# Convolution inputs: one 512-column product for the high part of the weights, and an add of the two halves of the bank

## The edit

The high and low rows now lie side by side in one tile, `hT2`. The high part of the weights meets both in one matmul of 512 columns that fills the whole bank: its first half holds the sum with `hTh`, its second half the product with `hTl`. The product of the low part of the weights still adds to the first half. ACT copies the second half into SBUF (`low_part`), DVE adds it to the first half into an SBUF tile `xs` and releases the bank there, and the five tap operations read `xs` instead of the bank. SiLU waits for a new signal `conv_done`. `high` changes places with the rows, and the two signals per guest and sixth load become one each.

```diff
-        hTl = view(slot_at[3], KD, TT * P, dt=F32R)
-        high = view(slot_at[3] + 2048, HIGHS, COLS, dt=F32R)
+        hT2 = view(slot_at[3], 2, KD, TT * P, dt=F32R)
+        hTh, hTl = (hT2[:, i] for i in range(2))
+        high = view(r_h, HIGHS, COLS, dt=F32R)
...
-        hTh = view(r_h, KD, TT * P, dt=F32R)
...
+        xs = view(r_w + 1536, 2, TT * P)
+        low_part = view(r_xn, 2, TT * P)
...
-                                pe.matmul(o, wh[:, i, :], hTh[:, k, :], start=(k == 0), stop=False)
-                                pe.matmul(o, wh[:, i, :], hTl[:, k, :], start=False, stop=False)
+                                pe.matmul(bank(ph, "x", c), wh[:, i, :], hT2[:, :, k, :],
+                                          start=(k == 0), stop=False)
                                 ins = pe.matmul(o, wl[:, i, :], hTh[:, k, :], start=False, stop=(k == KD - 1))
...
+                    if c < CT:
+                        act.wait_ge(*full(ph, "x", c))
+                        if c >= 2:
+                            act.wait_ge(*out_of(ph, "x", c - 2))
+                        nc.scalar.activation(low_part[:, c % 2, :], bank(ph, "x", c)[:, TT * P:2 * TT * P], ACT.Copy
+                                             ).then_inc(*part_out.up(ph))
                     e = c - 1
                     if 0 <= e < CT:
-                        act.wait_ge(*out_of(ph, "x", e))
+                        act.wait_ge(*conv_done.at(ph, e + 1))
...
-                    x_ = bank(ph, "x", c)[:, 0:TT * P]
+                    x_ = xs[:, c % 2, :]
...
-                    dve.wait_ge(*full(ph, "x", c))
+                    dve.wait_ge(*part_out.at(ph, c + 1))
+                    v.tensor_tensor(xs[:, c % 2, :], bank(ph, "x", c)[:, 0:TT * P], low_part[:, c % 2, :], ALU.add
+                                    ).then_inc(*drain(ph, "x", c))
+                    dve.wait_ge(*out_of(ph, "x", c))
...
-                    ins.then_inc(*drain(ph, "x", c))
+                    ins.then_inc(*conv_done.up(ph))
```

More of the change, by code:

```diff
@@ L461, in encoder @@
         quarter_used = sig("quarter_used", 6, 0)
-        guest_loaded = [sig(f"guest_loaded{e}", 1, 0, step=16) for e in range(2)]
-        sixth_loaded = [sig(f"sixth_loaded{e}", 1, 0, step=16) for e in range(2)]
+        guest_loaded = sig("guest_loaded", 2, 0, step=16)
+        sixth_loaded = sig("sixth_loaded", 2, 0, step=16)
         def in_layers(name, *how, **more):
@@ L488, in encoder @@
         u_ready = sig("u_ready", CT, 0)
+        part_out = sig("part_out", CT, 0)
+        conv_done = sig("conv_done", CT, 0)
         soft = sig("soft", 5, 0)
@@ L661, in load_guest @@
                     src = w_exp_gate[ds(l * EXPERTS + e, 1)].rearrange("a p f -> p (a f)")[:, SLOT - 2 * COLS:]
-                    sp.dma_start(guests[e].rearrange("p k f -> p (k f)"), src).then_inc(*guest_loaded[e].up(ph))
+                    sp.dma_start(guests[e].rearrange("p k f -> p (k f)"), src).then_inc(*guest_loaded.up(ph))
                 def load_sixth(e):
                     src = w_exp_gate[ds(l * EXPERTS + e, 1)].rearrange("a p f -> p (a f)")[:, 5 * COLS:6 * COLS]
-                    sp.dma_start(unused[e], src).then_inc(*sixth_loaded[e].up(ph))
+                    sp.dma_start(unused[e], src).then_inc(*sixth_loaded.up(ph))
                 def load_part(n, part, parts, signal=None):
@@ L1288, in first_pass @@
                                 pe.wait_ge(*tail_loaded[kind][k // 2].at(ph, 2))
+                            if j == 0 and kind == 0 and k == KD - 2:
+                                pe.wait_ge(*guest_loaded.at(ph, 2))
+                            if j == 0 and kind == 0 and k == 5:
+                                pe.wait_ge(*sixth_loaded.at(ph, 2))
                             for e in range(2):
[L1290 to L1293, removed]
                                 rows = (unused[e] if j == 0 and kind == 0 and k == 5
```

## The computation

```python
def ssd_mixer(z, xbc, dt_raw, conv_w, conv_b, dt_bias, a_log, d_skip, norm_g):
    b, s, _ = xbc.shape
    pad = SSM_CONV // 2
    u = lax.conv_general_dilated(xbc, conv_w.astype(xbc.dtype)[:, None, :], (1,), [(pad, pad)],
                                 dimension_numbers=("NWC", "WIO", "NWC"),
                                 feature_group_count=SSM_CONV_CH)
    u = jax.nn.silu(u + conv_b)
    ...

def reference(x, norm1_g, w_in, ...):
    for i in range(DEPTH):
        h = rms_norm(x, norm1_g[i])
        proj = h @ w_in[i]
        q, k, v, z, xbc, dt_raw, gate_a, gate_m = jnp.split(proj, SPLITS, axis=-1)
        ...
```

## Baseline

| what | value |
|---|---|
| median of three runs | 1746.02 us |
| the three runs | 1744.76, 1748.0, 1746.02 us |
| span of the profiled execution | 1742.8 us |
| PE busy over the span | 1694.6 us (97%) |
| DVE / ACT / POOL busy over the span | 713.3 / 685.1 / 668.0 us |
| one channel tile, start of L1999 to the next start, at 166.59 and 169.68 us | 3.09 us |
| start to start of the 256-column matmuls of L980 to L982, from 170.88 to 171.00 us | 0.12 us |
| the two transposes of L990 delay the next L980 (166.26 to 166.52 us instead of 0.12) | 0.14 us |
| 165 to 180 us: PE, DVE, ACT, POOL busy of 15.00 us | 15.00, 11.97, 8.79, 12.43 us |
| granted PE clock in all stretches read, 0 to 400 us | 1.00 |

### One profiled run, no edit

How to read it: one execution, slowest core, us unless ns; L and a number is a source line. 1 busy time by engine, 2 the same in 40 slices (tenths; PEclk the granted TensorE clock), 3 DMA queues, 4 the chain that set the end, 5 groups by cost and what they waited for, 6 DMA issues and landing times.

```text
span 1742.8 us, 23270 instructions
## 1 busy us (share of the span) xinstructions
PE 1694.6 (97%) x8975; PEld 1056.7 (61%) x8975; DVE 713.3 (41%) x1345; ACT 685.1 (39%) x1549; POOL 668.0 (38%) x536
## 2 busy tenths in 40 slices
PE   8999999999999999899999999999999999999997
PEld 6889877787434444343378898777864344443343
DVE  5728788524212212121276387865241212222122
ACT  5565787754211111111156567877541111111111
POOL 7888876894000000000077887768930000000000
PEclk9999999999999999999999999999999999999999
DMA  7554312667999999999954442227589999999997
GB/s 271 195 193 152 140 49 108 274 259 308 363 415 427 428 427 428 427 428 428 411 229 165 179 189 97 97 80 300 219 333 398 420 427 427 428 427 428 428 425 303
DMA packets 50707, 528.47 MB, mean 303 GB/s; under 512 B 5496, under 2 KB 8312, under 8 KB 20128
## 3 DMA queue, kind: packets, MB, share of 16 engines
q1 hardware_dynamic: 50560, 526.89, 74.2%
q0 software_dynamic: 32, 0.02, 0.0%
HBM read 525.82 MB, written 1.06 MB: 302 GB/s over the span
## 4 chain that ended last, share of the span: by engine, by line
PE 68%; DMA 9%; DVE 9%; SPq 5%; ACT 5%; issue 2%; POOL 1%; DVEq 0%; ACTq 0%
PE PS L1297 19%; PE PS L1325 10%; DMA view<-in_w_exp_down_dram 9%; PE PS L875 8%; PE PS L877 8%; PE PS L876 8%; SPq L678 5%; DVE view L2003 5%; PE PS L1237 2%; PE PS L1223 1%; DVE view L1999 1%; PE PS L1082 1%; PE PS L1224 1%; PE PS L863 1%; ACT view L1571 1%
## 5 line engine op out<-in xcount | busy, mean ns | idle before, releaser
L2370 POOL TENSOR_TENSOR view<-view,view 128x512 fp32r<-128x512 f32 x448 | 579.8, 1315 | 548.1 <-ACT view L1457 537.3
L1297 PE MATMUL PS<-view,view 128*64 128x512 f32 x2044 | 457.8, 600 | 15.1 <-issue 14.5
L1457 ACT ACTIVATE view<-view 128x512 fp32r<-128x512 f32 x448 | 275.1, 633 | 149.1 <-PE PS L877 146.9
L1297 PEld LDWEIGHTS PS<-view,view 128*64 128x64 f32 x2044 | 150.9, 138 | 292.0 <-issue 288.7
L875 PE MATMUL PS<-view,view 128*128 128x512 f32 x704 | 286.0, 406 | 5.6 <-POOL view L2370 3.7
L877 PE MATMUL PS<-view,view 128*128 128x512 f32 x704 | 275.5, 391 | 0.0
L876 PE MATMUL PS<-view,view 128*128 128x512 f32 x704 | 275.4, 391 | 0.0
L1325 PE MATMUL PS<-view,stb 128*64 128x512 f32 x1024 | 230.4, 597 | 8.4 <-DMA view<-in_w_exp_down_dram 5.5
L2270 DVE SCALAR_TENSOR_TENSOR view<-PS,gcol,view 128x512 fp32r<-128x512 f32 x64 | 48.1, 751 | 448.7 <-ACT view L1770 448.6
L875 PEld LDWEIGHTS PS<-view,view 128*128 128x128 f32 x704 | 132.8, 189 | 33.5 <-issue 5.8
L1325 PEld LDWEIGHTS PS<-view,stb 128*64 128x64 f32 x1024 | 71.3, 136 | 132.6 <-issue 117.0
(11 more groups left out here) (260 smaller groups left out, 2024.0 us busy)
## 6 DMA issues: line engine op xcount, KB each, us to landing
view<-in_w_exp_up_dram SPq DMA_DIRECT2D x56, 2048.0 KB, 25.8
view<-in_w_exp_down_dram SPq DMA_DIRECT2D x56, 2048.0 KB, 28.1
view<-in_w_mix_dram SPq DMA_DIRECT2D x54, 2048.0 KB, 7.7
view<-in_w_exp_gate_dram SPq DMA_DIRECT2D x52, 2048.0 KB, 28.8
view<-in_w_exp_gate_dram SPq DMA_DIRECT2D x20, 512.0 KB, 31.2
view<-in_w_exp_down_dram SPq DMA_DIRECT2D x20, 512.0 KB, 14.9
view<-in_w_exp_gate_dram SPq DMA_DIRECT2D x8, 1024.0 KB, 8.1
view<-in_w_exp_up_dram SPq DMA_DIRECT2D x8, 1024.0 KB, 9.3
```

The source lines that it names most:

```text
L1297: ins = pe.matmul(bank(ph, name, j)[e * CAP:(e + 1) * CAP, :], xgT1[:, k, at + e * CAP:at + (e + 1) * CAP], rows, start=(k == 0), stop=(k ...
L1457: nc.scalar.activation(highs(chunk), weights(slot8, chunk), ACT.Copy).then_inc(*high_ready.up(ph))
L2370: g_.tensor_tensor(weights(low8, chunk), weights(slot8, chunk), highs(chunk), ALU.subtract).then_inc(*low_ready.up(ph))
```

## Expected

PE bounds the convolution before; afterwards DVE's taps, delayed by POOL, lengthen its tiles. With 38 tiles at 1.5 to 2.0 us more, 57 to 76 us, all on the path, it predicted 1812 us, range 1780 to 1838 us.

## On the chip

The changed kernel takes 1831.43 us (median of five runs, 1830.74 to 1835.75), against 1746.03 us before (median of five, 1744.76 to 1748.0): 85.4 us more, a ratio of 1.05 with a 95% interval of 1.0489 to 1.0511. It is slower.

What follows compares the result with a forecast made beforehand.

Steps and rivals of the forecast that it cites:

- the taps and GpSimd would exclude each other: Convolution taps with both tensors in SBUF take turns with POOL operations: 0.48 us with POOL idle, 1.35 us beside one.
- a tile would take 4.6 to 5.1 us: Convolution channel tile, 3.09 us before, lifted to 4.6 to 5.1 us by two POOL operations delaying DVE.
- 3.1 us of DVE's own: DVE in each convolution tile: the added PSUM-reading add, estimated at 0.45 us, brings it to about 3.1 us, level with PE.
- two delays of 1.05 to 1.25 us: Two POOL operations of 1.27 us per convolution tile, each delaying DVE by 1.05 to 1.25 us.
- 0.4 us hidden: In each convolution tile, some 0.4 us of the POOL delays falls behind DVE's added add and costs nothing.
- the last five tiles of each layer would escape: PE and POOL run about five tiles ahead in the convolution, so only 38 tiles pay 1.5 to 2.0 us: 57 to 76 us.
- the likeliest case: Whole kernel at 1812 us, the slowed convolution tiles all on the path to attention; chance of slower 0.88.
- the product takes little from PE: Convolution matmuls on PE: two of 0.12 us become one of 0.23, about 0.08 us per tile, under 4 us over 48 tiles.
- The 1743 us: Rival: taps and POOL don't exclude each other, DVE keeps step with PE's shorter tile, kernel 1743 us; no separate chance given.

## Looking back

### Why the prediction was right, and which terms were off

**The main cause, stated outright.** After the change the convolution's tap operations on VectorE read both of their tensors from SBUF, and such an operation and one of GpSimd that reads SBUF take turns. In every channel tile two of the four taps wait for the two subtractions that GpSimd makes for the next weights: they take 1.53 and 1.40 us instead of 0.48. The tile grows from 3.09 to 4.81 us, 48 tiles follow one another on the path to attention, and the kernel goes from 1746.0 to 1831.4 us. With the sum put back into PSUM, and the new product, the copy by ScalarE and the added VectorE operation kept, the kernel took 1747.6 us. With nothing but a copy into SBUF added to the kernel before, it took 1828.9 us. With GpSimd's operations in the stage at half size it took 1783.4 us.

**That the taps and GpSimd would exclude each other: right.** It was read from the attention stage before the change, where an operation with both tensors in SBUF took 0.48 us with GpSimd idle and 1.35 us beside it. The Trainium skill, SBUF — State Buffer, section "Who interferes with whom", has the same rule: "A DVE instruction with two SBUF inputs contends with a GpSimd instruction that reads SBUF". The trace agrees: a tap that started 0.02 us after a subtraction of 1.26 us took 1.53 us, while a tap with one tensor in PSUM beside the same subtractions kept its 0.48 us.

**That a tile would take 4.6 to 5.1 us: 4.81 was measured, with luck in the terms.** The terms that were named, 3.1 us of DVE's own, two delays of 1.05 to 1.25 us and 0.4 us hidden, add up to 4.8 to 5.2 us and not to 4.6 to 5.1. DVE's own part is 2.86 us. Measured by the starts, the two delays are 1.04 and 0.91 us. All three are smaller than expected. Against this, the 0.4 us were to be hidden behind the add, and nothing is: ACT makes the high part of the next weights only after the SiLU that waits for the taps, so GpSimd starts 1.40 us after the add (170.14 against 168.74 us), just as the second tap does. 2.86 + 1.04 + 0.91 = 4.81 us: two terms that were too large make up for one that was missing.

**That the last five tiles of each layer would escape: wrong, and this is the term that was mis-sized.** The prediction let PE and GpSimd run ahead and counted 38 of 48 tiles, 57 to 76 us. In the trace GpSimd never gets ahead. Before nearly every pair of subtractions it idles for 2.12 us, waiting for ACT, which waits for DVE. Already before the change it idled for 0.54 us ahead of a pair, waiting for ACT. So every tile has its two collisions: three tiles at the start of the first layer take 4.69, 4.65 and 4.67 us, the later ones 4.82. In the last tile the four taps take even longer, 4.46 us instead of 4.00, since GpSimd goes straight on to the first multiplications of attention. The last tile of the first layer takes 5.36 us from its first start to the end of its taps, where it was 2.62. A stage is 23 distances from tile to tile and the last tile, so 23 × 1.72 + 2.74 = 42.3 us of the 42.6 us by which it grew are covered. The ten tiles that were to escape make 17 us at 1.72 us each, most of the 19 us between the measured 1831 and the 1812 us of the likeliest case.

**That the product takes little from PE: right, and it brought nothing.** The estimate was under 4 us over both layers. With the sum put back into PSUM a tile took 3.15 us instead of 3.09, PE being busy for all of the 15.00 us from 165 to 180 us and DVE for 13.81, and the kernel was 0.15% slower than before (0.05 to 0.24%). The 1743 us that the prediction named for a kernel without the exclusion were thus not reached: the run that comes nearest to it took 1747.6 us, 2.4 us more than the kernel before, timed beside it.

### What to carry to other kernels

Before a VectorE operand is moved from PSUM to SBUF, count the SBUF tensors of each instruction that reads it and look at what GpSimd does at that time: here an instruction that went from one to two SBUF tensors paid for each GpSimd operation that it met, while the same sum written back into PSUM took as long (0.43 us) and left the taps at 0.48 us. The rule of the Trainium skill, VectorE: DVE Perf Modes, section "Rules for kernel authors", allows to copy PSUM to SBUF first where many operations follow. Here the measurement decides against it: with GpSimd at work beside the taps the copy made one following operation faster (0.41 us instead of 0.55) and cost 83.8 us in all. One tensor from SBUF may be enough. In the run with the copy alone, the first bias operation of each layer, whose one tensor is the copy in SBUF, took 0.87 us; both started while GpSimd was at a subtraction (in the first layer 125.06 to 126.35 us). The other 46 took 0.41 us:

```profile
125.64 0.87 DVE L2001 TENSOR_SCALAR view<-view,vcol 128x256 f32<-128x256 f32 x1
...
168.07 0.41 DVE L2001 TENSOR_SCALAR view<-view,vcol 128x256 f32<-128x256 f32 x1
```

And before letting part of a stage escape a slowdown because another engine runs ahead, follow the order of instructions on each engine between them: one in-order engine that waits for the slow one ties them all together.

### What was not expected

The exclusion shows in both directions, but unevenly: the second of two subtractions took 1.47 us instead of 1.26 when a tap was due between them, while the taps lost 1.04 and 0.91 us. And the granted clock of PE, 1.00 (2.4 GHz) in every stretch of the stage before the change, was below that on average in two stretches after the change where PE waited much. The rows give, for a stretch, its length, then busy us and counts of PE, PEld, DVE, ACT and POOL, the granted clock, the DMA share and GB/s:

```profile
124.00:165.00 41.00, 31.10 (x166) 25.98 (x164) 37.66 (x51) 16.35 (x40) 23.36 (x18) 0.96 0.38 148
165.00:200.00 35.00, 22.94 (x128) 18.80 (x126) 33.72 (x44) 15.04 (x38) 19.83 (x15) 1.00 0.31 118
200.00:245.00 45.00, 30.11 (x164) 24.64 (x165) 41.39 (x53) 18.89 (x47) 25.72 (x20) 0.94 0.25 96
```

Within them, the clock was at 0.50 (1.2 GHz) from 134 to 137 us, after PE had been idle for 2.11 us until 133.19 us, and from 240 to 246 us, in the later part of an idle time of 4.24 us, which ended at 242.01 us, and beyond it. After idle times of 1.58 and 1.53 us (until 142.67 and 147.48 us) it stayed at 1.00. From 140 us on a tile takes 4.8 us in all three stretches, so the lower clock didn't lengthen the tiles while DVE set the pace. The second fall reaches into attention, where PE was busy again; what it cost there is not shown.
